# Squares of x queued ahead of the projections' copies, and loads moved, in a decoder layer on eight cores

## The edit

The squares of a tile (XS) are queued ahead of the four V groups, where they stood between them; the forget gates (F) and the loads of the next tile of x (LX) move in the list. Tile x=2 gets buffers of its own and is loaded ahead of the second and third key block; the four loads of the first tile are issued ahead of the branch that parts odd and even cores. The tables of angles are loaded once for two heads on odd cores, and the angles are computed in three parts. The first three branch weights, the first gates and the gated heads are loaded at other places of the queues (LB, END, GL). In the last stage the gate weights are loaded in blocks of columns, the embeddings come already turned (p_T), the last tile is turned ahead of the tile before's last block, and its final norm and store are split in four. The longest parts of the diff:

```diff
-        self.x_at = {x: int(odd and x in (2, 4)) for x in self.norms}
+        self.x_at = {x: (0 if x < 2 else 2 if x in (2, 4) else 1) if odd else (1 if x == 2 else 0) for x in self.norms}
...
+            m["XQ"] = [[FIRST_X + 8192 * i for i in range(4)], [49152, 57344, 65536, m["SQ"] + 12288]]
+            assert m["SQ"] + 12288 + 8192 <= 155728
...
+        total = len(self.wk_list)
+        while self.wk_next < total + 3:
             x = self.wk_next
             if x >= 3 and self.wk_end[x - 3] is None:
                 return
-            self.items.append(("LW", x))
+            self.items.append(("LW", x) if x < total else ("LB", x - total))
             self.wk_next += 1
...
-        for i in range(8, 16):
+        for i in (range(8, 16, 2) if odd else range(8, 16)):
             for t in (ctx if odd else own):
-                for g in ([("Kc", i, t, 0)] if odd else [("K", i, t, 0), ("Q", i, t, 0)]):
+                for g in ([("Kc", i, t, 0), ("Kc", i + 1, t, 0)] if odd else [("K", i, t, 0), ("Q", i, t, 0)]):
                     self.tab_of[g] = len(self.tabs)
                 self.tabs.append(t)
-        self.tab_left = [1 if odd else 2] * len(self.tabs)
+        self.tab_left = [2] * len(self.tabs)
...
-        self.load_wk()
         for x in (0, 1):
             for k in range(4):
                 add(("LX", x, k))
+        self.load_wk()
...
                 for j in range(4):
+                    add(("XS", t + 2, j))
+                for j in range(4):
                     self.group(("V", 0, t, j))
-                    add(("XS", t + 2, j))
                 self.normal(t + 2)
-                self.forget(t)
                 for k, kind in enumerate(("K", "Q", "Z")):
-                    self.group((kind, 0, t, 0))
                     if t + 3 in self.norms:
                         for q in ((0, 1), (2,), (3,))[k]:
                             add(("LX", t + 3, q))
+                    self.group((kind, 0, t, 0))
+                    if k == 0:
+                        self.forget(t)
...
+        self.in_windows, self.turn = False, -1
+        for b in range(3):
+            self.bank_free[b] = ("a_P", len(self.steps))
+        for b in (3, 4):
+            self.bank_free[b] = ("v_On", self.oend[-1])
+        self.group(late[1])
         add(("END",))
-        for g in late[1:]:
+        for k, g in enumerate(late[2:]):
+            if k < 4:
+                add(("GL", k))
             self.group(g)
...
         for t in self.ctx[1:-1]:
             for j in range(4):
+                add(("XS", t + 2, j))
+            for j in range(4):
                 self.group(("V", 0, t, j))
-                add(("XS", t + 2, j))
             self.normal(t + 2)
-            self.forget(t)
             for i in range(3):
-                self.group(("Kc", i, t, 0))
                 for q in ((0, 1), (2,), (3,))[i]:
                     add(("LX", t + 3, q))
+                self.group(("Kc", i, t, 0))
+                if i == 0:
+                    self.forget(t)
...
+        for j in range(4):
+            add(("XS", 6, j))
         for j in range(TILES[t][1]):
             self.group(("V", 0, t, j))
         at = {}
         for k, x in enumerate(range(6, 10)):
+            n = 8 * k + 4 if k else 2
             for q in range(4):
-                at.setdefault(8 * k + q, []).append(("XS", x, q))
+                if k:
+                    at.setdefault(8 * k, []).append(("XS", x, q))
                 if x < 9:
-                    at.setdefault(8 * k + 6, []).append(("LX", x + 1, q))
-            at.setdefault(8 * k + 5, []).append(("XN", x))
-            at.setdefault(8 * k + 7, []).append(("F", NORM[x][0]))
+                    at.setdefault(n + 1, []).append(("LX", x + 1, q))
+            at.setdefault(n, []).append(("XN", x))
+            at.setdefault(n + 5, []).append(("F", NORM[x][0]))
...
-            if n % 3 == 0 and x < 9:
-                add(("TA", x))
-                if x + 2 < 9:
-                    add(("LP", x + 2))
+            if x < 9:
+                add(("TA", x, n % 3))
+            if n % 3 == 0 and x + 2 < 9:
+                add(("LP", x + 2))
+            self.group(g)
             if n % 3 == 2 and x < 9:
                 add(("TS", x))
...
-        for i in range(8, 12):
+        for pair in (8, 10, 12, 14):
             for t in self.ctx:
-                self.group(("Kc", i, t, 0))
-        for t in self.ctx:
-            for j in range(TILES[t][1]):
-                self.group(("V", 3, t, j))
-        for i in range(12, 16):
-            for t in self.ctx:
-                self.group(("Kc", i, t, 0))
+                self.group(("Kc", pair, t, 0))
+                self.group(("Kc", pair + 1, t, 0))
+            if pair == 10:
+                for t in self.ctx:
+                    for j in range(TILES[t][1]):
+                        self.group(("V", 3, t, j))
...
-                if x == 2 and k == 0 and P.odd:
-                    e.wait_ge(d_wv[2], 16)
+                if x == 2 and k == 0:
+                    e.wait_ge(d_wv[1], 16)
                 if P.x_after[x] is not None:
                     e.wait_ge(v_xn, NCH * P.x_after[x] + 4 * (k + 1))
-                e.dma_start(out=B.x_quarter(x, k).rearrange("p (c w) -> p c w", w=w),
-                            in_=src[:, 4 * k:4 * k + 4, :]).then_inc(x_sem(P, x)[k], 16)
+                if x > 0:
+                    e.dma_start(out=B.x_quarter(x, k).rearrange("p (c w) -> p c w", w=w),
+                                in_=src[:, 4 * k:4 * k + 4, :]).then_inc(x_sem(P, x)[k], 16)
...
+            elif kind == "LB":
+                n = it[1]
+                x = len(P.wk_list) + n
+                if n == 0:
+                    e.wait_ge(d_cast, 16 * 66)
+                e.wait_ge(pe_g, P.wk_end[x - 3])
+                e.dma_start(out=wabr[x % 3], in_=WAB_s[n]).then_inc(d_wab[x % 3], 16)
             elif kind == "END":
-                e.wait_ge(d_cast, 16 * 66)
-        no, nt = P.no, P.nt
+                if P.odd:
+                    e.wait_ge(p_rp, len(P.rope))
+                    e.wait_ge(v_M, P.n_min)
+                else:
+                    e.wait_ge(pe_g, P.wv_end[-1])
+                    stores_done(e, d_vs, len(P.vtile))
+                stores_done(e, d_sg, P.gates["G", 17, P.own[-1], 0] + 1)
+                for n in range(2):
+                    gates(n)
...
-        for n in range(3):
-            branch_weights(n)
         stores_done(e, d_sg, 32 * nt)
-        for n in range(2):
-            gates(n)
...
-        e.dma_start(out=PGr[:, 0:4, :], in_=PG_s[0:4].rearrange("c p t -> p c t")).then_inc(d_pg[0], 16)
-        e.dma_start(out=upr, in_=UP_s.rearrange("c p t -> p c t")).then_inc(d_tail, 16)
-        for c4 in range(1, 4):
-            e.dma_start(out=PGr[:, 4 * c4:4 * c4 + 4, :],
-                        in_=PG_s[4 * c4:4 * c4 + 4].rearrange("c p t -> p c t")).then_inc(d_pg[c4], 16)
-        embeddings(1)
+        for b in range(4):
+            e.dma_start(out=PGr[:, :, b * 512:(b + 1) * 512],
+                        in_=PG_s[:, :, b * 512:(b + 1) * 512].rearrange("c p t -> p c t")).then_inc(d_pg[b], 16)
+            if b == 0:
+                e.dma_start(out=upr, in_=UP_s.rearrange("c p t -> p c t")).then_inc(d_tail, 16)
...
+            if t < no - 1:
+                e.dma_start(out=out_d[t * 128:(t + 1) * 128, :], in_=xt[t % 3]).then_inc(d_out[t % 3], 16)
+            else:
+                e.dma_start(out=out_d[t * 128:(t + 1) * 128, 0:512], in_=xt[t % 3][:, 0:512]).then_inc(d_out[t % 3], 16)
+                e.wait_ge(v_y, no + 2)
+                e.dma_start(out=out_d[t * 128:(t + 1) * 128, 1024:1536],
+                            in_=xt[t % 3][:, 1024:1536]).then_inc(d_out[t % 3], 16)
...
         def turn(t):
-            if t >= 1:
-                e.wait_ge(a_sig, 4 * t)
-                e.wait_ge(v_up, 4 * t)
-            e.wait_ge(d_pin[t % 2], 16 * (t // 2 + 1))
-            for c in range(2):
-                ins = e.transpose(out=ps[6][:, c * 128:(c + 1) * 128], in_=pin[t % 2][:, c * 128:(c + 1) * 128], identity=ident32[:])
-            ins.then_inc(pe_h2T, 1)
+            if t == no - 1:
+                e.wait_ge(v_x2, 4 * t + 2)
+            elif t >= 1:
+                e.wait_ge(a_sig, 4 * t - 1)
+                e.wait_ge(v_up, 4 * t - 1)
             e.wait_ge(v_h2, t + 1)
             for half in range(2):
-                pk = ps[4 + half][:].bitcast(BF16)
+                pk = ps[half if t == no - 1 else 4 + half][:].bitcast(BF16)
...
+            lhs = mxt[no % 2] if t == no - 1 else h2T
             for b in range(4):
-                if b >= 2:
-                    e.wait_ge(a_sig, 4 * t + b - 1)
+                s = 4 * t + b
+                if t == no - 2 and b == 3:
+                    turn(no - 1)
+                if b >= 2 or t == no - 1:
+                    e.wait_ge(a_sig, s - 1)
+                if t == 0:
```

(130 more changed lines are left out.)

93 lines of the change are left out of this document (39 added, 54 removed).

## The computation

```python
h = rmsnorm(x, g_norm[i])
proj = h @ w_in[i]
qa, ka, va, za, qb, kb, vb, fb, zb, ga, gb = jnp.split(proj, SPLIT_POINTS, axis=-1)
oa = moba_attention(rope(qa), rope(ka), va)          # 8 heads of 128
ya = (oa * jax.nn.silu(za)) @ w_branch_a[i]
ob = fox_attention(qb, kb, vb, log_sigmoid(fb + b_f[i]))   # 8 heads of 128
yb = (ob * jax.nn.silu(zb)) @ w_branch_b[i]
mixed = jax.nn.sigmoid(ga) * ya + jax.nn.sigmoid(gb) * yb
x = x + mixed @ w_out[i]
pg = jax.nn.sigmoid(rmsnorm(x, g_ple[i]) @ w_ple_gate[i])
x = x + (p[i] @ w_ple_up[i]) * pg                    # p: 256 wide
return rmsnorm(x, g_final)
```

## Baseline

| what | before |
|---|---|
| median of 3 runs | 3020.28 us (3019.37 to 3204.72) |
| profiled execution, its time | 3019.57 us |
| its span, slowest core (core 7) | 3017.4 us |
| odd cores | 3015.4 to 3017.4 us |
| even cores | 2982.8 to 2985.7 us |
| TensorE matmuls busy, core 7 | 2879.4 us, 95% |
| VectorE, ScalarE, GpSimd busy | 54%, 46%, 15% |
| chain that ended last | PE 86%, DMA 5%, DVE 4%, issue 2% |

### Profiler output for the unedited kernel

The page is one execution under the profiler, slowest core; times in us unless marked ns, Lnnn a source line. Parts: engine busy times, 40 slices in busy tenths (PEclk is TensorE's granted clock), DMA queues, the critical chain, the costliest instruction groups (busy, mean ns, idle before and its releaser), DMA issues.

```text
span 3017.4 us, 65434 instructions; the slowest of 8 cores (2982.8 to 3017.4 us)
## 1 busy us (share of the span) xinstructions
PE 2879.4 (95%) x19508; PEld 1627.6 (54%) x19508; DVE 1643.8 (54%) x3402; ACT 1397.8 (46%) x2614; POOL 454.4 (15%) x557
## 2 busy tenths in 40 slices
PE   5888999999999999999999999999999899899997
PEld 2344444445666666666566656665666455444443
DVE  5535434142777767776886776577574144333332
ACT  3333220103777767777566655565566200134343
POOL 0000002130000010000121111112111133122222
PEclk9899999999999999999999999999999999999998
DMA  7354537464454434434455465466556577722322
GB/s 208 147 143 124 138 79 195 123 181 98 86 98 89 99 75 91 92 67 88 85 130 123 107 124 133 104 137 132 127 121 132 175 211 213 259 74 74 111 74 75
DMA packets 213779, 372.87 MB, mean 124 GB/s; under 512 B 44320, under 2 KB 159136, under 8 KB 205216
## 3 DMA queue, kind: packets, MB, share of 16 engines
q1 hardware_dynamic: 159696, 261.52, 28.8%
q0 software_dynamic: 24560, 93.43, 18.6%
q10 hardware_dynamic: 29184, 13.63, 1.6%
HBM read 391.04 MB, written 97.12 MB: 162 GB/s over the span
## 4 chain that ended last, share of the span: by engine, by line
PE 86%; DMA 5%; DVE 4%; issue 2%; ACT 1%; POOL 1%; ACTq 0%; SPq 0%; DVEq 0%; POOLq 0%
PE ps L1302 34%; PE ps L1299 13%; PE ps L1349 10%; PE ps L1327 9%; PE ps L1400 6%; PE ps L1449 6%; PE ps L1409 5%; DVE arena L1720 1%; DMA arena<-MK_s 1%; DMA bigb<-c_big 1%; DMA arena<-PG_s 1%; DMA arena<-TB_s 1%; PE ps L1457 1%; DVE arena L1706 1%; PE ps L1263 0%
## 5 line engine op out<-in xcount | busy, mean ns | idle before, releaser
L1302 PE MATMUL ps<-arena 128*128 128x384 bf16 (+1 forms) x6400 | 1432.1, 348 | 10.8 <-ACT arena L1551 5.6
L1302 PEld LDWEIGHTS ps<-arena 128*128 128x128 bf16 x6400 | 626.1, 99 | 427.8 <-issue 39.5
L1582 ACT ACTIVATE arena<-arena 128x384 bf16<-128x384 f32 (+3 forms) x880 | 533.1, 620 | 227.0 <-DVE arena L1799 192.3
L1349 PEld LDWEIGHTS ps<-arena 128*128 128x128 bf16 x5408 | 441.9, 98 | 313.8 <-issue 42.0
L1349 PE MATMUL ps<-arena 128*128 128x129 bf16 x5408 | 596.2, 221 | 15.2 <-DVE arena L1819 9.6
L1586 ACT ACTIVATE arena<-ps 128x384 bf16<-128x384 f32 (+3 forms) x880 | 438.2, 498 | 326.3 <-PE ps L1327 324.6
L1327 PE MATMUL ps<-arena 128*128 128x384 bf16 (+3 forms) x1760 | 581.7, 331 | 5.9 <-DVE arena L1799 5.7
L1799 DVE TENSOR_TENSOR arena<-ps,arena 128x384 f32<-128x384 f32 (+3 forms) x880 | 489.4, 565 | 164.3 <-PE ps L1327 153.4
L1299 PE MATMUL ps<-arena 128*128 128x512 bf16 x2048 | 499.5, 385 | 12.5 <-DVE arena L1720 9.9
L1819 DVE TENSOR_TENSOR arena<-arena 128x384 bf16<-128x384 bf16 (+2 forms) x832 | 343.3, 426 | 201.9 <-ACT arena L1586 189.3
L1299 PEld LDWEIGHTS ps<-arena 128*128 128x128 bf16 x2048 | 201.5, 99 | 221.3 <-issue 34.1
(11 more groups left out here) (115 smaller groups left out, 1734.1 us busy)
## 6 DMA issues: line engine op xcount, KB each, us to landing
arena<-w_main POOLq DMA_DIRECT2D x96, 512.0 KB, 6.2
arena<-MK_s SPq DMA_DIRECT2D x80, 384.0 KB, 5.8
arena<-V_s SPq DMA_DIRECT2D x16, 1032.0 KB, 5.5
arena<-w_v POOLq DMA_DIRECT2D x32, 512.0 KB, 10.4
arena<-x_T SPq DMA_DIRECT2D x16, 1024.0 KB, 8.3
arena<-TB_s SPq DMA_DIRECT2D x32, 512.0 KB, 4.8
arena<-SG_s SPq DMA_DIRECT2D x16, 832.0 KB, 7.1
arena<-x_tok SPq DMA_DIRECT2D x13, 1024.0 KB, 5.1
```

Source lines behind the costliest of these rows:

```text
L1302: ins = e.matmul(pk[:, 0:w], lhsT=B.wk[P.wk[gk, a] % 3][:, c, :], rhs=B.hT[t][:, c, :], start=(c == 0), stop=(c == NCH - 1))
L1349: ins = e.matmul(ps[b][:, col:col + 129], lhsT=B.PT[n % 6][:, j * 128:(j + 1) * 128], rhs=B.V[par][:, kt, :], start=(kt == 0 and j == j0), ...
L1582: e.activation(out=B.PT[n % 6][:, c_lo:w], in_=B.Sp[n % 3][:, c_lo:w], func=AF.Exp, bias=B.ccol[:, i, kt:kt + 1], scale=1.0).then_inc(a_P, 1)
```

## A guess before measuring

The prediction took the kernel as bound by TensorE, busy for 2879.4 of 3017.4 us. Its terms summed to 69 us, cut to 54 us for waits that return elsewhere, giving 2966 us in a range of 2938 to 2995 us.

## Timing with the edit

Change in run time: -1.5%.

The changed kernel takes 2976.38 us (median of 4 runs) against 3021.09 us for the kernel before beside it: 0.9851 of its time, 95% interval 0.9831 to 0.9870, so about 45 us less. For some of the kernels further down most executions were disturbed by a slower state of the chip; of those the lowest time and the profiled execution (never a disturbed one) are given and no median.

What follows compares the result with a forecast made beforehand.

Steps and rivals of the forecast that it cites:

- waits for sums: First 350 us: squares queued ahead of the projections' copies take away 28 of 39.7 us that the sums wait for VectorE.
- 10 us for gates: First 350 us: forget gates placed after other groups lose 10 of 13.5 us of waiting for the normalized tile.
- 3 us for a constant: First stage: 3 us saved with the constant that the first gates no longer wait for.
- 4 us of clock: First stage: fewer pauses of TensorE should give back about 4 us of clock; granted clock was 0.87 from 60 to 150 us.
- first loads ahead of the branch: Start of the kernel: loads issued ahead of the branch should give back 2 us.
- the halved table loads: Tables of angles: halved loads and split angles hardly touch a wait of TensorE, 1 us.
- The blanket deduction of 15 us: Whole kernel: some waits return elsewhere, as DMA and ScalarE keep the same work, so 54 of 69 us count.
- The end of attention: TensorE waits 7.4 us for branch weights and ScalarE stands at gated-head loads; 8 us saved together.
- 5 us (gate weights): Last stage: gate weights loaded in column blocks take away 5 of 6.6 us of waiting.
- 3 us (last tile): Last stage: the last tile's early turn takes away 3 us, an estimate.
- 3 us (split store): Tail: the split last store takes 3 of the 16 us behind the last matmul, an estimate.
- The other side: First 100 us: delayed key blocks and reordered loads starve TensorE, squares delay PSUM copies; 39.7 us return, time 3025 us.

## Looking back

### Why the prediction was right, and where it missed

The forecast was 2966 us, faster by 54 us; measured were 2976.4 us against 3021.1 us, 45 us faster. The direction and the main cause were right. One step was wrong, the largest term was mis-sized, and that the number still came near is in part luck: several terms that differed from their forecast made up for each other. Core 3, used below, is one of the four odd cores, which end last.

**The main cause of the gain** is the order of the first stage, in which tiles of x are normalized while projections run. ScalarE used to square a tile of x in four parts between the copies of four projection groups, so that TensorE, done with the groups, stood 4 to 5 us per tile before it could sum the squares, and then ran at the lower clock. With only the squares moved ahead, in the kernel before, the time was 2995.2 us against 3019.6 us; with only the squares moved back, in the changed kernel, it was 3004.8 us against 2973.6 us. The whole first stage brought 42.5 us on core 3 (it ends, with the start of the V heads 8 to 11, at 335.3 us, before at 377.8 us): about 27 us by the squares, and the rest for the most part by the later forget gates, whose return cost 17 us at the same point.

**The forecast for this stage** was 47 us: 28 us of waits for sums, 10 us for gates, 3 us for a constant, 4 us of clock, 2 us for first loads ahead of the branch. Measured were 42.5 us, so it was about right in sum, but not in its parts.

The waits for sums were the largest term of the forecast and mis-sized: 28 of 39.7 us were to go, although 14.7 of these are the very first wait, before TensorE has any work, so that only 25 us stood behind it. On core 3 they fell from 39.4 to 29.8 us, by 9.6 us. Of the four waits behind projection groups (3.9 to 5.4 us each) 1.4 us are left, but the first wait grew from 14.8 to 15.7 us, the third tile's from 1.5 to 4.4 us, and a later tile has a new one of 4.3 us. With the gates put back at the normalization neither the 1.4 nor the 4.3 us were there, which fits that TensorE now comes to these sums earlier; that is not shown. The gates' waits (12.1 us) and the constant's (4.4 us) went altogether. In sum idle time fell by 28 us where 43 us were forecast.

The clock made up for most of it: it gave back 14 us, over three times the 4 us allowed for. The waits that went had been followed by slower matmuls: behind the pauses for sums and for the constant the granted clock was 0.50, in the projections behind three of the four pauses for gates 0.61 to 0.66. A sum took 2.05 us behind the wait and 1.02 us without, so a wait here costs more than its own length. The page "TensorE: Matmul & The Clock Gate" of the Trainium skill (the remark under its title) says that matmul throughput doubles once the engine has been at work for a while; the trace agrees in the factor, 2.05 us against 1.02 us.

The first loads ahead of the branch brought nothing that shows: on core 3 they were issued at 1.1 us in place of 2.6 us, but the first sum of squares started at 15.7 us in place of 14.8 us (on core 7 at 14.0 in place of 14.7 us).

**The step that failed** is the one on the halved table loads: that they "hardly touch a wait of TensorE: 1 us". To load a table of angles once for two heads, the change projects the keys of two heads in turn, tile by tile. Both weight blocks of a pair then come free within 3 us of each other at its end instead of one every five groups, and the load of the next block stands in the GpSimd queue behind the rotations of the pair (rotary positions; the last step of each runs on GpSimd), which lag. On core 3 TensorE waited 20.0 and 6.3 us for weights that had never been late before, and the part from the first rotated keys to the attention windows grew by 26.9 us, from 285.5 to 312.4 us. With the pairing undone alone the kernel took 2959.6 us, 17 us less than with it; with the pairing kept and two weight loads put five rotations earlier in the queue it took 2961.5 us and the 20.0 us wait was gone. The halved loads themselves brought nothing that shows: with single loads the same part took 287.6 us. The forecast looked at what the table loads cost and not at what the order of work that they need does to another ring of buffers. The blanket deduction of 15 us from the sum ("some waits will come back elsewhere") happened to cover about half of the 26.9 us; that is luck, as no such wait was named.

On the queue, the Trainium skill's page "TensorE: Matmul & The Clock Gate", in the table under its title, calls the queue of GpSimd a strict FIFO. The trace agrees: the weight load started at 450.4 us, directly behind the eighth rotation, while the block it fills was free at about 431 us.

**The end of attention** was forecast at 8 us, for the waits on branch weights and on the loads of the gated heads. From the start of the windows to the first output product core 3 won 14.6 us: 9.6 us of idle time and 5.0 us of busy time for the same 14055 matmuls. In the kernel before ScalarE issued sixteen loads of the gated heads, 9.5 us long, while copies of the gates' PSUM banks waited behind them, and TensorE stood 6.6 us; this wait is gone. A second pause of 6.6 us, for the branch weights, turned into 6.3 us for the gated heads, which are now loaded later. So that wait was not saved, its cause changed; and what is left of the 14.6 us is not traced to one part of the change.

**The last stage** was forecast at 5 us (gate weights), 3 us (last tile), 2 us (embeddings) and 3 us (split store). The wait for gate weights on core 3 fell from 6.8 to 1.6 us, but that for the mixed tiles rose from 0.7 to 4.2 us, so that only 1.7 us remained. The last tile's early turn brought more: the gap of 5.0 us between the last two tiles' products, with the transposes in it, is gone, and the block of 5.30 us behind it now takes 3.62 us. A tile takes 30.25 us in place of 30.47 us without the embeddings' transposes, 2.6 us over 12 tiles. From the end of the last matmul to the end of the span the time fell from 15.9 to 14.5 us, half of what was expected of the split. Each of these is read from the traces; no run has one of them alone.

**The other side** that was named, starved first loads and late copies that bring the time to 3025 us, came only in small part. The key blocks that were delayed in the first 100 us made no wait. But the loads of the second tile of x, which stay behind the branch, went out later (at 9.0 us in place of 5.4 us on core 3, at 10.3 us in place of 5.3 us on core 7), and on core 7 the sum for that tile waited 10.9 us in place of 4.0 us (on core 3 4.0 us as before). The larger loss was in weight blocks, 400 us later. Even cores did end earlier still, by 66 us and more, and that was worth nothing.

### What to carry to other kernels

When small jobs of one engine are woven between the copies that wait for TensorE, queue those that TensorE will need next ahead of the copies, as long as the copies have slack. Leave the very first wait, before there is any work, out of what can be saved; count with the pause also the matmuls that run at the lower clock behind it (here 14 us of busy time on top of 28 us of waits). Before regrouping a loop to share one load, go through every other ring of buffers that the loop turns: which blocks now come free together, and what stands ahead of their next loads in the queue that issues them. And judge a part by the cores that end last: here the even cores won 66 to 79 us where the odd ones won 44 to 51 us.

### What was unexpected of the hardware

A tensor add of GpSimd that waits for VectorE holds back a DMA that has nothing to do with it: the weight load went out 19 us after its buffer was free, and moved ahead of five of these adds it went out at 431.0 us, released by TensorE, and TensorE did not wait for it. The rotations shared by VectorE and GpSimd run at 3.64 us each for 512 columns and the matmuls of a group at 3.45 us, so a lag once there (the first table landed 19 us after its load was issued) was never made up within a pair.
